# Latent attention: the rotary key's product first, products spread over the slots, weights' low parts by VectorE

**Profile.** The page is one execution under the profiler, slowest core; times in us unless marked ns, Lnnn a source line. Parts: engine busy times, 40 slices in busy tenths (PEclk is TensorE's granted clock), DMA queues, the critical chain, the costliest instruction groups (busy, mean ns, idle before and its releaser), DMA issues.

```text
span 2465.7 us, 27233 instructions
## 1 busy us (share of the span) xinstructions
PE 2350.7 (95%) x10316; PEld 1854.8 (75%) x10316; DVE 1327.5 (54%) x2108; ACT 1049.3 (43%) x1684; POOL 605.5 (25%) x336
## 2 busy tenths in 40 slices
PE   6899998999999999997889999999999999999999
PEld 4567886878888887675677888887666677888887
DVE  5667376244444434557747545446477746444455
ACT  4444277333323344445445423235455545323234
POOL 3332355640000055332222000004544440000022
PEclk9899999999999999998999999999999999999999
DMA  4111222333233332111012333332211112333232
GB/s 147 35 37 52 84 86 77 111 103 103 94 90 111 95 102 77 43 57 33 18 54 77 103 94 107 94 102 78 85 52 59 57 57 86 102 94 99 90 102 69
DMA packets 56721, 198.29 MB, mean 80 GB/s; under 512 B 6416, under 2 KB 6928, under 8 KB 56592
## 3 DMA queue, kind: packets, MB, share of 16 engines
q1 hardware_dynamic: 55296, 194.28, 25.3%
q10 hardware_dynamic: 1296, 2.27, 0.3%
HBM read 194.43 MB, written 2.10 MB: 80 GB/s over the span
## 4 chain that ended last, share of the span: by engine, by line
PE 72%; DVE 15%; ACT 7%; issue 3%; POOL 2%; ACTq 0%; DVEq 0%; POOLq 0%
PE bank L1259 23%; PE bank L1261 23%; PE bank L1260 23%; DVE stats_sb L1788 2%; PE bank L1265 1%; DVE pt_lo L1609 1%; DVE t_tiles L1797 1%; ACT w_hi L1404 1%; ACT pt_hi L1429 1%; ACT t_tiles L1454 1%; POOL w_lo L1923 1%; POOL m_tiles L1959 1%; DVE w_hi L1588 1%; DVE t_tiles L1668 1%; ACT qk_hi L1429 1%
## 5 line engine op out<-in xcount | busy, mean ns | idle before, releaser
L1259 PE MATMUL bank<-a_hi,w_hi 128*128 128x512 f32 x1512 | 615.3, 407 | 33.9 <-POOL a_lo L1946 13.9
L1260 PE MATMUL bank<-a_lo,w_hi 128*128 128x512 f32 x1512 | 595.3, 394 | 0.0
L1261 PE MATMUL bank<-a_hi,w_lo 128*128 128x512 f32 x1512 | 594.5, 393 | 0.0
L1259 PE MATMUL bank<-h_hi,w_hi 128*128 128x512 f32 x1296 | 516.1, 398 | 6.9 <-DVE h_lo L1853 3.5
L1261 PE MATMUL bank<-h_hi,w_lo 128*128 128x512 f32 x1296 | 505.1, 390 | 0.0
L1260 PE MATMUL bank<-h_lo,w_hi 128*128 128x512 f32 x1296 | 505.0, 390 | 0.0
L1923 POOL TENSOR_TENSOR w_lo<-w_raw,w_hi 128x1024 fp32r<-128x1024 f32 x157 | 376.9, 2404 | 496.0 <-ACT w_hi L1404 446.4
L1404 ACT ACTIVATE w_hi<-w_raw 128x1024 fp32r<-128x1024 f32 x335 | 351.4, 1051 | 314.6 <-PE bank L1261 303.1
L1578 DVE TENSOR_TENSOR w_lo<-w_raw,w_hi 128x1024 fp32r<-128x1024 f32 x202 | 251.2, 1245 | 235.1 <-ACT w_hi L1404 233.2
L1259 PEld LDWEIGHTS bank<-a_hi,w_hi 128*128 128x128 f32 x1512 | 287.5, 190 | 110.2 <-issue 43.3
L1261 PEld LDWEIGHTS bank<-a_hi,w_lo 128*128 128x128 f32 x1512 | 287.5, 190 | 61.6
(11 more groups left out here) (293 smaller groups left out, 2678.6 us busy)
## 6 DMA issues: line engine op xcount, KB each, us to landing
w_raw<-in_weights SPq DMA_DIRECT2D x359, 512.0 KB, 3.5
x_resid<-in_x ACTq DMA_DIRECT2D x8, 256.0 KB, 9.2
out<-x_resid SPq DMA_DIRECT2D x8, 256.0 KB, 2.0
m_tiles<-in_p SPq DMA_DIRECT2D x6, 256.0 KB, 3.7
mats<-in_mats SPq DMA_DIRECT2D x1, 320.0 KB, 8.1
cos_sb<-in_rope SPq DMA_DIRECT2D x1, 256.0 KB, 8.8
sin_sb<-in_rope SPq DMA_DIRECT2D x1, 256.0 KB, 9.6
t_tiles<-in_positions SPq DMA_DIRECT2D x1, 256.0 KB, 3.8
```

The lines of the kernel that those rows point to most:

```text
L1259: pe.matmul(out, w_parts[0], x_parts[0], start=start, stop=False)
L1260: pe.matmul(out, w_parts[0], x_parts[1], start=False, stop=False)
L1261: return pe.matmul(out, w_parts[1], x_parts[0], start=False, stop=stop)
```

**Starting point.**

| | before |
|---|---|
| time, median of 3 | 2463.88 us (2463.44 to 2466.66) |
| the profiled execution's own time | 2467.0 us |
| its span | 2465.7 us |
| TensorE matmul busy | 2350.7 us, 95% |
| VectorE busy | 1327.5 us, 54% |
| ScalarE busy | 1049.3 us, 43% |
| GpSimd busy | 605.5 us, 25% |
| mean granted TensorE clock | 0.987 |

**Task.**

```python
def mixer_ab(x, cos_a, sin_a, cos_b, sin_b, w_in, q_norm, w_q_up, kv_norm, w_kv_up, w_out):
    h = x @ w_in                       # o1..o5: q, k, v of a (512 each), latents 384 and 256, rotary key 32
    qa = apply_rope(h[..., :o1].reshape(shape_a), cos_a, sin_a, A_ROT)
    ka = apply_rope(h[..., o1:o2].reshape(shape_a), cos_a, sin_a, A_ROT)
    va = h[..., o2:o3].reshape(shape_a)
    out_a = dilated_mixture(qa, ka, va).astype(x.dtype)
    cq = rms_norm(h[..., o3:o4], q_norm, RMS_EPS)
    qb = (cq @ w_q_up).reshape(B, S, B_HEADS, B_NOPE + B_ROPE)
    q_pe = apply_rope(qb[..., B_NOPE:], cos_b, sin_b, B_ROPE)
    qb = jnp.concatenate([qb[..., :B_NOPE], q_pe], axis=-1)
    ckv = rms_norm(h[..., o4:o5], kv_norm, RMS_EPS)
    kv = (ckv @ w_kv_up).reshape(B, S, B_HEADS, B_NOPE + B_V)
    k_pe = apply_rope(h[..., o5:].reshape(B, S, 1, B_ROPE), cos_b, sin_b, B_ROPE)
    kb = jnp.concatenate([kv[..., :B_NOPE], jnp.broadcast_to(k_pe, (B, S, B_HEADS, B_ROPE))], axis=-1)
    vb = kv[..., B_NOPE:]
    out_b = dense_attention(qb, kb, vb, (B_NOPE + B_ROPE) ** -0.5).astype(x.dtype)
    return jnp.concatenate([out_a, out_b], axis=-1) @ w_out
```

**Patch.** Six things change. The rotary key's latent tile is projected first instead of last, and its rotation, the root of the query latents and the table made from both are planned beneath the other latents' products. In the first latent slot the query latents are split before the key latents are scaled, and the rotary key's split comes after the key root. The streams of projections in a latent slot are given 7 steps (8 in the first) instead of 11 (15), so that they reach over the slot. The values of mixture heads 6 and 7 come one slot after their probabilities are turned, as the latent heads' do. Weights' low parts are made by VectorE instead of GpSimd from the latents' slot to the first feed-forward of the second block (from which VectorE makes them in both kernels). In the first block, VectorE instead of ScalarE rounds the weights of five more output tiles of a gate.

```diff
--- before.py
+++ after.py
@@ -602,9 +602,9 @@
     gate_a(4)
     scan(KT - 1)
     split_hr(KT - 1)
-    p.add("round_by", arg="act")
     for n in (6, 1, 3, 5, 7):
         gate_a(n)
+    p.add("round_by", arg="act")
     p.outputs([("w_rnn_proj", "w_rnn_proj", n) for n in range(KT)], "hr", ALL_K, h, merge,
               lambda n: (("merged", n),), together=0)
     norm_tile, norm_square, norm_finish = rms_norm("mlp", h, lambda k: ("x", "mix", k), (("tile", "w_up", 31),),
@@ -688,7 +688,7 @@
     run(project_p(0, 0, KT))
     p.flush()
     p.add("load_mask", before=p.take(("xr", 0)))
-    embed(0, "ple", h, "ab", a, (("tile", "ab_latent", 5),), True)
+    embed(0, "ple", h, "ab", a, (("tile", "ab_latent", QL + KVL - 1),), True)
     p.add("logs")
 
 
@@ -794,39 +794,50 @@
         sq = mom.square(m[i], (("latent", i),), ("lat_sq", [m[6]]))
         p.add("gain_latent", i, n=i, buf=m[i], before=(("latent", i), sq), arg=at)
 
+    kpe = QL + KVL
+
     def latents():
-        for i in range(QL + KVL + 1):
+
+        def root():
+            q_mom.root(p.bank(0, 2, ("rstd", "q_lat")), 1.0 / Q_LORA, RMS_EPS, frees=(("q_up_in", 7),), over=B_DIM, step=m[6])
+
+        for i in (kpe, *range(kpe)):
             got = p.bank(0, 2, ("latent", i))
             yield from p.products([("ab_latent", "ab_latent", i, got)], "ab", ALL_K, a)
             p.add("latent", i, n=i, bank=got[0], buf=m[i], before=p.take(m[i]))
             p.free[m[i]] = (("hi", "lat", i), ("lo", "lat", i))
             if i < QL:
                 gain_latent(q_mom, i, ("q_norm", i))
+            if i == 0:
+                p.later(2, lambda: p.add("rotate_kpe", buf=m[kpe], tmp=m[6], before=(("latent", kpe),),
+                                         before_tmp=p.take(m[6], ("kpe_rot",))))
+            if i == QL - 1:
+                p.later(2, root)
+            if i == QL:
+                p.later(2, lambda: p.add("root_table", before=(("rstd", "q_lat"), ("kpe_rot",))))
             yield
 
     lat_free = lambda i: (("tile", "ab_q_up", 7),) if i < QL else (("tile", "ab_kv_up", 7),)
 
+    def split_latent(i):
+        p.split("lat", i, a[i], m[i], (("gain_latent", i),), lat_free(i), lo="pool" if i % 2 else "dve")
+
     def first_latent():
 
 
-        kpe = QL + KVL
-        for i in range(QL, QL + KVL):
+        for i in range(QL):
+            split_latent(i)
+        yield
+        for i in range(QL, kpe):
             gain_latent(kv_mom, i, ("kv_norm", i - QL))
-        for i in range(QL):
-            p.split("lat", i, a[i], m[i], (("gain_latent", i),), lat_free(i), lo="pool" if i % 2 else "dve")
         yield
-        q_mom.root(p.bank(0, 2, ("rstd", "q_lat")), 1.0 / Q_LORA, RMS_EPS, frees=(("q_up_in", 7),), over=B_DIM, step=m[6])
-        yield
-        p.add("rotate_kpe", buf=m[kpe], tmp=m[6], before=(("latent", kpe),), before_tmp=p.take(m[6], ("kpe_rot",)))
-        for i in range(QL, QL + KVL):
-            p.split("lat", i, a[i], m[i], (("gain_latent", i),), lat_free(i), lo="pool" if i % 2 else "dve")
-        p.split("lat", kpe, a[kpe], m[kpe], (("kpe_rot",),), (("kpe_copied", 1, 1),), lo="dve", rows=slice(B_NOPE, B_DIM))
-        p.free[m[kpe]] = (("hi", "lat", kpe), ("lo", "lat", kpe))
-        yield
-        p.add("root_table", before=(("rstd", "q_lat"), ("kpe_rot",)))
+        for i in range(QL, kpe):
+            split_latent(i)
         head = qkv_latent(0)
         yield from some_of(head, QL)
         kv_mom.root(p.bank(0, 2, ("rstd", "kv_lat")), 1.0 / KV_LORA, RMS_EPS, frees=(("kv_up_in", 7),), step=m[6])
+        p.split("lat", kpe, a[kpe], m[kpe], (("kpe_rot",),), (("kpe_copied", 1, 1),), lo="dve", rows=slice(B_NOPE, B_DIM))
+        p.free[m[kpe]] = (("hi", "lat", kpe), ("lo", "lat", kpe))
         yield from head
 
     def qkv_latent(hh):
@@ -874,11 +885,12 @@
             p.free["cos", 0], p.free["sin", 0] = (("rot_cos", "ab_", 3, "k"),), (("rot_sin", "ab_", 3, "k"),)
             rotary_tables("b", "freq_b", "sign_b", ("cos", 0), m[6], ("rstd", 0))
             p.add("logs")
+            p.add("rest_by", arg="dve")
             part, steps = latents(), latent_steps
         elif slot < n_a + 1 + B_HEADS:
-            part, steps = qkv_latent(slot - n_a - 1), 2 * head_steps + 1
+            part, steps = qkv_latent(slot - n_a - 1), head_steps + 2
             if slot == n_a + 1:
-                part, steps = first_latent(), 2 * head_steps + 5
+                part, steps = first_latent(), head_steps + 4
         elif slot == n_a + 1 + B_HEADS:
             p.flush()
             load_p(1, m[0:2])
@@ -893,11 +905,11 @@
             part, steps = some_of(steps_2, (KT - 3) * ahead_2), (KT - 3) * ahead_2
         soft, turns, vals = slot - 2, slot - 3, slot - 4
         softmax = None if not 0 <= soft < n_ab else mixture_softmax(soft) if soft < n_a else latent_softmax(soft - n_a)
-        if 0 <= turns < n_a:
+        if 0 <= turns < n_a - 2:
             values = chained(mixture_turns(turns), mixture_values(turns))
         else:
-            values = in_turn(mixture_values(vals) if n_a <= vals < n_ab else None, mixture_turns(turns) if 0 <= turns < n_ab else None)
-        weave((part, steps), (softmax, 4), (values, 8, 0.3 if turns == 0 else 0.12 if turns < n_a else 0.05))
+            values = in_turn(mixture_values(vals) if n_a - 2 <= vals < n_ab else None, mixture_turns(turns) if 0 <= turns < n_ab else None)
+        weave((part, steps), (softmax, 4), (values, 8, 0.3 if turns in (0, n_a - 2) else 0.12 if turns < n_a else 0.05))
 
         def values_of(i):
             return (("pv", i, 3),)
```

**Forecast.** The prediction took TensorE to bound the kernel nearly everywhere, but a chain through VectorE from 1120 to 1255 us. Its terms, -8 -3 -5 -2 -3 +8.7, summed to -12 us: 2452 us, between 2439 and 2467.

**After the run.** The kernel now needs 0.51% more time.

| | before | after |
|---|---|---|
| time, median | 2464.51 us (2463.44 to 2466.66) | 2477.94 us (2474.18 to 2481.61) |
| ratio | | 1.0051, 95% interval 1.0035 to 1.0067 |
| span of the profiled execution | 2465.7 us | 2475.9 us |
| TensorE, VectorE, ScalarE, GpSimd busy | 2350.7, 1327.5, 1049.3, 605.5 us | 2358.4, 1347.3, 1045.9, 557.1 us |
| mean granted TensorE clock | 0.987 | 0.983 |

A forecast was written before the change was run, and what follows sets the result against it.

The forecast's parts named there:

- TensorE does not bound the kernel between 1120 and 1255 us; a chain through VectorE does.: From 1120 to 1255 us TensorE idles 11.6 and 18.9 us; VectorE, busy 26.3 of 30 and 71.6 of 105, carries the waits.
- Spreading a head's products over its slot takes perhaps 5 us of the 18.9: Latent heads, 1150 to 1255 us: spreading products over the slot saves 5 of TensorE's 18.9 idle us.
- the clock 2 more: Latent heads, 1150 to 1255 us: a gain of 2 us, where the lower clock costs up to 12 us.
- The other side: Latent heads: late roundings hold TensorE about 2 us in each of eight, sum +11, 2475 us; slower had chance 0.14.
- 8 of the 11.6 us: Opening of the latent stage, 1120 to 1150 us: 8 of TensorE's 11.6 idle us are saved.
- 3 of the 6 us of clock: Opening, 1120 to 1150 us: 3 us gained of up to 6 us that the lower clock costs.
- +8.7: 1120 to 1255 us: about seven weight chunks at 1.245 us each on VectorE add 8.7 us to the chain's engine.
- some 3 us: Keeping GpSimd off the weights ends collisions that stretched VectorE operations to 2.73 and 1.78 us; saves some 3 us.
- The moved rounding near 440 us at nothing: Near 440 us: the moved weight rounding was forecast to change the time by nothing.

**Why the prediction was wrong.**

The main cause of the slowdown is the spread of a latent head's products over its slot. Undoing it alone in the changed kernel took the time from 2477.94 us (1.0051 of before) to 2468.46 us (1.0004), undoing it together with the move of the low parts gave 2463.22 us (0.9990), and adding it alone to the kernel before cost 17.6 us (1.0070). It moves each head's query and key so late that TensorE waits for their low parts (16.7 us instead of 3.3), and it comes with a lower clock. Of the 11.5 us that the latent stage lost in the profiles, 4.6 are idle time of TensorE (all its waits together grew less than those for the low parts, since others shrank), and 6.9 are the same matmuls taking longer, at a mean granted clock of 0.87 instead of 0.90.

- *TensorE does not bound the kernel between 1120 and 1255 us; a chain through VectorE does.* This was right for the kernel before: from 1145 to 1255 us 16.4 of TensorE's 19.7 us of waits end on VectorE. In the kernel after, 16.7 of 23.4 us end on GpSimd. The loss lies inside the latent stage, from the first latent copy to the last head's read: 171.9 us against 160.4.
- *"Spreading a head's products over its slot takes perhaps 5 us of the 18.9, and the clock 2 more."* This is the step that failed, in its sign. The prediction saw idle TensorE and took work that is spread out to fill it. Part of it did: the waits for turned probabilities fell from 10.7 to 1.7 us. But the products have a deadline, the head's first scores early in the next slot, and between them lies a serial path over three engines: the read on VectorE (0.7 us), the roundings on ScalarE (1.15), two low parts on GpSimd (2.5), with small gaps and overlaps 4.15 us in all. In the kernel before, one such path ran without a wait of TensorE: its read began at 1217.65 us and the scores at 1222.73, 5.1 us. The low parts were ready at 1221.67, 1.1 us early.

```profile
1217.65 0.68 DVE L1826 TENSOR_TENSOR m_tiles<-bank,m_tiles 128x512 f32<-128x512 f32 x1
1219.17 2.50 POOL L1946 TENSOR_TENSOR qk_lo<-m_tiles,qk_hi 64x512 fp32r<-64x512 f32 x2 [11.98 <-PE bank L1261]
1222.73 0.40 PE L1259 MATMUL bank<-qk_hi 96*128 96x512 f32 x1
```

  Of the other seven heads two already waited, two had 1.1 and 1.3 us to spare, and three 3.3 to 5.2. By the step counts (7 instead of 11) the splits were moved from about 0.50 to 0.79 of a slot of some 15 us, an estimated 4.3 us later. Then TensorE waited for `qk_lo`, the low parts of query and key, 16.7 us in seven waits instead of 3.3 in two, and a head took 1.7 us more. With the early projections put back in the changed kernel, TensorE had 6.3 us less idle time and 5.9 us less busy time for the same 657 matmul records (from the first latent copy to 20 us behind the last head's read), and its granted clock there rose from 0.87 to 0.90: about half of the spread's price is waiting, and half the same matmuls at a lower clock, where the prediction had credited the clock with a gain. That the waits made the clock fall was not tried by itself. The spread cost 7.9 us (low parts on VectorE) to 13.6 us (in the kernel before) over seven heads, and another 3.3 to 5.0 us in the opening.
- *The other side, "hold TensorE about 2 us in each of eight heads ... 2475 us".* This had the place and the length of the waits (seven of 2.4 us in the mean). Its stated form had the roundings queued behind weight work on a full VectorE, and that was not needed: with the weights' low parts back on GpSimd in the changed kernel the waits for `qk_lo` were no shorter and the time 2476.98 us. That its sum comes near the measured 2477.94 us is in part luck: it still counted 8 and 3 us of gain in the opening, where 0.5 us came, and took no account of the 9.0 us by which the waits for the turned probabilities' low parts (`pt_lo`) shrank, nor of the clock. It was given too small a chance, since the 5.1 us of room were in the trace before and were not compared with the path.
- *"I credit 8 of the 11.6 us and 3 of the 6 us of clock" for the early rotary key and root.* The opening gained 0.5 us in the change, and 4.3 to 4.8 us once the projections were early again. Two things can have taken the rest; no run separates them. The latent products are no longer without idle time: TensorE was busy 35.0 of 35 us there before and 32.6 after. And the splits of the latents, the second root and the first head's own chain still lie between the last latent and the first head. The clock gave nothing in the change: from 1120 to 1150 us it was 0.80 before and 0.63 after.
- *VectorE's weight work "+8.7" less "some 3 us" of collisions ended.* The net of +5.7 us was near: with early projections the move cost 5.2 us (2468.46 against 2463.22 us on one chip). With the spread in place the same move cost 1.0 us between the medians (2477.94 against 2476.98; 1.0051 and 1.0041 of before, with overlapping intervals), which is within the noise. The 8.7 us stood for about seven chunks between 1120 and 1255 us; the traces show five there, on GpSimd before and on VectorE after, and eleven on VectorE between 1085 and 1265 us. VectorE's scaling of probabilities got shorter. VectorE's groups of that stretch (count, busy us, mean ns), kernel before:

```profile
L1797 DVE TENSOR_SCALAR t_tiles<-t_tiles,stats_sb 128x512 f32<-128x512 f32 x37 | 22.5, 607 | 1.3
```

  Kernel after:

```profile
L1809 DVE TENSOR_SCALAR t_tiles<-t_tiles,stats_sb 128x512 f32<-128x512 f32 x36 | 17.7, 493 | 1.3
L1590 DVE TENSOR_TENSOR w_lo<-w_raw,w_hi 128x1024 fp32r<-128x1024 f32 x11 | 13.5, 1225 | 10.0 <-ACT w_hi L1416 9.9
```

  Changed kernel with the weights' low parts alone back on GpSimd:

```profile
L1808 DVE TENSOR_SCALAR t_tiles<-t_tiles,stats_sb 128x512 f32<-128x512 f32 x36 | 20.1, 558 | 1.3
```

  The Trainium skill (SBUF — State Buffer, "Who interferes with whom") says that such a scaling can enter a mode with two ports, in which it contends with GpSimd for a shared pair of SBUF ports that the first to issue keeps for its whole instruction. By the same section of the Trainium skill a VectorE operation with two inputs in SBUF contends with a GpSimd instruction that reads SBUF. The traces agree on the scaling: the scaling took 558 ns on average beside GpSimd's weight work and 493 without, while `pt_lo`, with one input in PSUM, took 692 and 691 ns. The trade was still no gain, since 13.5 us of work came for 2.4 us saved in this group (20.1 to 17.7 us).
- *The moved rounding near 440 us at nothing.* Not contradicted: the first addition to the residual starts at 513.4 us before and 512.0 after, while profiles of programs that are the same up to there reach the latents at 1088.1 and 1085.2 us.

What stays open: undoing the spread and the low parts left the kernel 0.1% faster than before (0.9990, 0.9981 to 0.9999), 3.5 us, and how that divides between the earlier key and root, the later values of two mixture heads and the moved rounding was not tried. Nor is it settled why only part of the spread's cost went when the late link was shortened. With the query's split alone planned earlier, the waits for `qk_lo` halved (16.7 to 8.6 us), the waits for turned probabilities and outputs grew by 5.3 us, and the kernel took 2474.17 us (1.0034 of before, against 1.0051). With a head's key low part alone on VectorE it took 2475.20 us (1.0032).

**What to carry to other kernels.**

Idle time on an engine is no reason to spread its work out: look for the consumer that comes next, add up the serial path from the product to it, and compare the sum with the room that the trace shows now (here 4.15 us in 5.1 us of room, in one head of eight). Count all waits of the engine, since one kind can grow while another shrinks, and look at its clock: here half of the price was not waiting. In a stage whose chain runs over several engines, start the work that others wait for early and let the idle time lie at its end. Work moved off a slow engine is paid on the fast one; where that one carries the chain, the contention that ends has to be worth more than that price.

**What the runs showed of the hardware.**

A stretch can look busier and do less. Two neighbouring stretches of the windows view, kernel before and then after:

```profile
1120.00:1135.00 15.00, 7.30 (x27) 4.16 (x26) 14.58 (x17) 7.37 (x13) 5.50 (x3) 0.77 0.00 1
1135.00:1150.00 15.00, 11.12 (x37) 7.40 (x38) 11.76 (x25) 7.12 (x15) 2.54 (x2) 0.83 0.12 35
```

```profile
1120.00:1135.00 15.00, 7.83 (x33) 5.21 (x31) 11.38 (x20) 8.32 (x16) 2.73 (x2) 0.77 0.13 36
1135.00:1150.00 15.00, 12.41 (x26) 7.32 (x25) 7.73 (x17) 6.65 (x13) 2.78 (x2) 0.50 0.00 0
```

In both kernels the clock was 0.77 in the first stretch, with TensorE busy 7.3 and 7.8 of 15 us. In the kernel after it was then 0.50 for the whole of the next 15 us, the lower of its two levels (1.2 GHz), against a mean of 0.83 before: TensorE was busy longer than before (12.4 against 11.1 us) and did fewer matmuls (26 records against 37). Matmuls with 512 columns follow each other at 0.43 us in that stretch, and at 0.23 us near 1115 us, where the clock was 1.00 (chain of the kernel after: start us, us, what):

```profile
1115.29 0.23 PE bank L1273
1148.28 0.43 PE bank L1273
```

What made the clock fall in one kernel and not in the other was not tried. A busy share has to be read beside the count and the clock.
